# Sharing the level products of a bidirectional gated recurrence between its two directions, and moving three steps of the norms

## The edit

The forward and the backward direction of one head now take their levels in turn (`unit_level`). Both write into one pair of tiles, one of queries and one of keys: at each level the forward direction fills one set of half blocks, the backward direction the other. One product of keys by queries for each block of 128 tokens serves both, and one masked copy, whose mask is the maximum of the two masks, takes both directions' entries. The tiles for mixed values go from three buffers to two pairs. In the norms, the low part of the last weight chunk goes from VectorE to GpSimd (layer norms only), VectorE centres its first tile after the variance and not before, and the low part of tile t is made two tiles behind y and not one. Some small tiles move to other places in memory.

```diff
@@ -163,8 +163,17 @@
             s = j % RAW
             dve.wait_ge(w.high, i * RAW + (w.c0 + j + 1))
+            if j == SPLIT:
+                dve.wait_ge(w.low, i * RAW + (w.c0 + j))
             nc.vector.tensor_tensor(w_lo[:, s % SPLIT, 0:w.cols], raw[:, s, 0:w.cols],
                                     w_hi[:, s % SPLIT, 0:w.cols].bitcast(F32), ALU.subtract).then_inc(w.low, 1)
+
+        def split_low_by_pool(pool, w, j):
+
+            pool.wait_ge(w.high, w.c0 + j + 1)
+            pool.wait_ge(w.low, w.c0 + j)
+            nc.gpsimd.tensor_tensor(w_lo[:, j, 0:w.cols], raw[:, j, 0:w.cols], w_hi[:, j, 0:w.cols].bitcast(F32),
+                                    ALU.subtract).then_inc(w.low, 1)
         def chunks(eng, n, body, first=0):
...
@@ -1365,12 +1374,9 @@
                 if self.kind == "ln":
                     dve.wait_ge(nm["mean_sq"], self.at("mean_sq", 0))
-                    self.centre(dve, BY_PE)
                     dve.wait_ge(nm["sum"], self.summed())
                     nc.vector.tensor_tensor(rstd[:, :], bank[7][:, :], rstd[:, :], ALU.subtract).then_inc(nm["var"], 1)
-                    if self.before:
-                        self.before.last_low(dve)
-                    for t in range(BY_PE + 1, EARLY):
+                    for t in range(BY_PE, EARLY):
                         self.centre(dve, t)
                 elif self.before:
...
@@ -1378,7 +1384,7 @@
                     for t in range(KD - 2, KD):
                         self.source.full_there(dve, t)
-                for t in range(KD + 1):
+                for t in range(KD + 2):
                     if t < KD:
                         if t >= 3 and self.kind != "final":
...
@@ -1400,8 +1406,8 @@
                         if t == 1:
                             self.centre(dve, EARLY)
-                    if t and self.right:
-                        v = t - 1
+                    if t >= 2 and self.right:
+                        v = t - 2
                         self.full_there(dve, v)
                         dve.wait_ge(nm["high"], self.at("high", v))
...
@@ -1412,6 +1418,8 @@
                 if self.kind == "final":
                     return
+                if self.kind == "ln":
+                    split_low_by_pool(pool, self.before.follow.w, SPLIT - 1)
                 for t in range(0, KD, 2):
                     pool.wait_ge(nm["y"], self.at("y", t))
...
@@ -1938,10 +1946,9 @@
         REGION = at
         kx, at = sb("gla_k", [P, 4, T], at=at)
-        mixed, at = sb("gla_mixed", [P, 3, T], at=at)
+        mixed, at = sb("gla_mixed", [P, 4, T], at=at)
         ksum, at = sb("gla_key_sum", [P, T], at=at)
         kds, at = sb("gla_keys_decayed", [P, 5 * P], at=at)
-        kd_tm, at = sb("gla_kd_tm", [P, 5, P], at=at)
         inside, at = sb("gla_inside", [P, T], at=at)
         LATE = at
...
@@ -1956,7 +1963,10 @@
         SLACK = KD * P * 4
         kc = [sb(f"gla_kc{s}", [P, LC], at=raw_at + s * CHUNK * 4 + SLACK)[0] for s in range(RAW)]
-        level_mask = [sb(f"gla_masks{d}", [P, LEVELS * P], U8, at=split_at + d * CHUNK * 4 + SLACK)[0] for d in range(2)]
+        level_mask, _ = sb("gla_masks", [P, LEVELS * P], U8, at=split_at + SLACK)
+        kd_tm, _ = sb("gla_kd_tm", [P, 3, P], at=split_at + CHUNK * 4 + SLACK)
+        kdc_tm, _ = sb("gla_kd_ctx_tm", [P, 2, P], at=split_at + 2 * CHUNK * 4 + SLACK)
+        assert 3 * P <= CHUNK - KD * P
         lbs, at = sb("gla_lb", [P, 6, U7], at=split_at + 3 * CHUNK * 4 + SLACK)
         gain_hg, at = sb("gla_gain", [P, 1], at=at)
...
@@ -2006,7 +2016,7 @@
         LOGS = {7: 0, 18: 1, 30: 2, 44: 3}
         GATES = {8: 1, 20: 2, 34: 3}
-        SCANS = {-1: 0, 2: 1, 12: 2, 15: 3, 25: 4, 28: 5, 39: 6, 42: 7}
+        SCANS = {-1: 0, 1: 1, 12: 2, 15: 3, 25: 4, 28: 5, 39: 6, 42: 7}
         def job(q):
...
@@ -2040,6 +2050,17 @@
             t = c * size + (size - 1 if u % 2 == 0 else 0)
             return slice(t, t + 1)
+
+        def unit_level(n):
+
+            hd, r = n // (2 * LEVELS), n % (2 * LEVELS)
+            return 2 * hd + r % 2, r // 2
+
+        def level_queries(m):
+            return mixed[:, 2 * (m % 2), :]
+
+        def level_keys(m):
+            return mixed[:, 2 * (m % 2) + 1, :]
         def halves(ap, u, n):
...
@@ -2166,16 +2187,16 @@
                 gates(0)
                 for n in range(JOBS):
-                    u, l = n // LEVELS, n % LEVELS
+                    u, l = unit_level(n)
                     pool.wait_ge(g["exp"], n + 1)
-                    if n >= 3:
-                        pool.wait_ge(g["level"], n - 2)
+                    if n >= 4 and n % 2 == 0:
+                        pool.wait_ge(g["level"], n // 2 - 1)
                     eq, ek, _ = halves(dec[:, n % 4, :], u, l)
-                    mq, mk, _ = halves(mixed[:, n % 3, :], u, l)
+                    mq, mk = halves(level_queries(n // 2), u, l)[0], halves(level_keys(n // 2), u, l)[1]
                     nc.gpsimd.tensor_tensor(mq, halves(hq(u // 2), u, l)[0], eq, ALU.mult)
                     nc.gpsimd.tensor_tensor(mk, halves(kx[:, u % 4, :], u, l)[1], ek, ALU.mult).then_inc(g["mult"], 1)
-                    if l == 2:
-                        to_end(u)
+                    if n % LEVELS == 2:
+                        to_end(n // LEVELS)
                     if n in GATES:
                         gates(GATES[n])
...
@@ -2243,7 +2264,7 @@
                     if half == 0 and u:
                         act.wait_ge(g["kv"], u)
-                    dst = kd_tm[:, 0:3, :] if half == 0 else kd_tm[:, 3:5, :]
+                    dst = kd_tm[:, :, :] if half == 0 else kdc_tm[:, :, :]
                     src = bank[5][:, 0:(3 - half) * P].rearrange("t (c k) -> t c k", c=3 - half)
                     nc.scalar.activation(dst, src, ACT.Copy).then_inc(g["turned_out"], 1)
...
@@ -2437,15 +2458,14 @@
                     nc.vector.tensor_tensor(since, hq(u // 2), since, ALU.mult).then_inc(g["state"], 1)
-                def select(n):
-                    u, l = n // LEVELS, n % LEVELS
-                    hd, d = u // 2, u % 2
-                    dve.wait_ge(g["level"], n + 1)
+                def select(m):
+                    hd, l = m // LEVELS, m % LEVELS
+                    dve.wait_ge(g["level"], m + 1)
                     dve.wait_ge(g["diag_out"], hd + 1)
-                    if n:
-                        dve.wait_ge(g["pred"], n)
-                    nc.vector.copy_predicated(aT[:, hd % 2, :, :], level_mask[d][:, l * P:(l + 1) * P].unsqueeze(1).to_broadcast([P, NB, P]),
-                                              bank[3 + n % 2][:, :].rearrange("s (c t) -> s c t", c=NB)).then_inc(g["pred"], 1)
+                    if m:
+                        dve.wait_ge(g["pred"], m)
+                    nc.vector.copy_predicated(aT[:, hd % 2, :, :], level_mask[:, l * P:(l + 1) * P].unsqueeze(1).to_broadcast([P, NB, P]),
+                                              bank[3 + m % 2][:, :].rearrange("s (c t) -> s c t", c=NB)).then_inc(g["pred"], 1)
                 def gla(n):
...
@@ -2457,8 +2477,8 @@
                     if u is not None:
                         states(u)
-                    if 3 <= n < JOBS + 3:
-                        select(n - 3)
+                    if 3 <= n < JOBS + 3 and n % 2 == 0:
+                        select(n // 2 - 2)
                     hd = due(n, 26, 2 * LEVELS, HG - 1)
                     if hd is not None:
...
@@ -2486,9 +2506,9 @@
                     if p == 0:
                         self.low(dve, 0, 0, True)
-                    if p in (2, 3):
+                    if p == 2:
                         dve.wait_ge(sec_par, 64)
-                        nc.vector.tensor_copy(level_mask[p - 2][:, :], masks_in[p - 2][:, :])
+                        nc.vector.tensor_tensor(level_mask[:, :], masks_in[0][:, :], masks_in[1][:, :], ALU.max)
                     if p - 1 in TURNS:
                         head_rope(TURNS[p - 1])
...
@@ -2588,13 +2608,13 @@
                         mm.then_inc(w.used, 1)
-                def level(n):
-                    pe.wait_ge(g["mult"], n + 1)
-                    if n >= 2:
-                        pe.wait_ge(g["pred"], n - 1)
-                    x = mixed[:, n % 3, :]
+                def level(m):
+                    pe.wait_ge(g["mult"], 2 * m + 2)
+                    if m >= 2:
+                        pe.wait_ge(g["pred"], m - 1)
                     for c in range(NB):
-                        mm = nc.tensor.matmul(bank[3 + n % 2][:, blk(c)], x[:, blk(c)], x[:, blk(c)], start=True, stop=True)
+                        mm = nc.tensor.matmul(bank[3 + m % 2][:, blk(c)], level_keys(m)[:, blk(c)], level_queries(m)[:, blk(c)],
+                                              start=True, stop=True)
                     mm.then_inc(g["level"], 1)
...
@@ -2623,7 +2643,7 @@
                         pe.wait_ge(g["state"], 5 * u)
                     for c in range(2):
```

(11 more changed lines are left out.)

## What the kernel has to compute

```python
def gla_chunked(q, k, v, logf, s0):
    ...
    def step(S, inp):
        qc, kc, vc, lf = inp
        b = jnp.cumsum(lf, axis=-2)
        diff = b[:, :, :, None, :] - b[:, :, None, :, :]
        decay = jnp.where(mask, jnp.exp(jnp.minimum(diff, 0.0)), 0.0)
        A = jnp.einsum('bhtk,bhsk,bhtsk->bhts', qc, kc, decay)
        o = jnp.einsum('bhts,bhsv->bhtv', A, vc) + jnp.einsum('bhtk,bhkv->bhtv', qc * jnp.exp(b), S)
        ...

def hgrn2_bidirectional(px, pc, lb_l, gain):
    ...
    ox_f, _ = gla_chunked(*hgrn2_prep(qx, ix, ffx, lb_l[0]), sc_f)
    ...
    ox_b, _ = gla_chunked(*map(flip, hgrn2_prep(qx, ix, fbx, lb_l[1])), sc_b)
    # readout uses ox_f + flip(ox_b)

def layer_norm(x, g, b=None):
    xf = x.astype(jnp.float32)
    mu = jnp.mean(xf, axis=-1, keepdims=True)
    xc = xf - mu
    var = jnp.mean(xc * xc, axis=-1, keepdims=True)
    y = xc * lax.rsqrt(var + LN_EPS) * g.astype(jnp.float32)
    if b is not None:
        y = y + b.astype(jnp.float32)
    return y.astype(x.dtype)
```

## Baseline

| | |
|---|---|
| time, median of 3 runs | 2078.27 us (2074.05 to 2079.64) |
| profiled execution | 2075.96 us, span 2074.3 us |
| TensorE busy | 1986.2 us, 96% |
| VectorE busy | 1235.6 us, 60% |
| ScalarE busy | 874.7 us, 42% |
| GpSimd busy | 367.7 us, 18% |
| mean granted TensorE clock | 0.989 of full speed |

### Profiler output for the unedited kernel

The page is one execution under the profiler, slowest core; times in us unless marked ns, Lnnn a source line. Parts: engine busy times, 40 slices in busy tenths (PEclk is TensorE's granted clock), DMA queues, the critical chain, the costliest instruction groups (busy, mean ns, idle before and its releaser), DMA issues. The chain is left out here.

```text
span 2074.3 us, 27304 instructions
## 1 busy us (share of the span) xinstructions
PE 1986.2 (96%) x9702; PEld 1597.9 (77%) x9702; DVE 1235.6 (60%) x1894; ACT 874.7 (42%) x1357; POOL 367.7 (18%) x412
## 2 busy tenths in 40 slices
PE   8999999999999899999999999899998899999998
PEld 6667576888888677678888886798876778888886
DVE  3687657888677556766565335678776553333333
ACT  4445725444412534444443226566447542222221
POOL 0043401011000010000000002677637610000000
PEclk9999999999999999999999999899999999999999
DMA  5511034666354322223333222111110023332321
GB/s 178 147 60 42 1 92 133 193 200 190 128 171 151 102 74 89 81 81 91 101 92 117 98 78 69 34 42 41 61 53 1 32 71 102 92 100 92 123 95 44
DMA packets 52780, 193.95 MB, mean 93 GB/s; under 512 B 5808, under 2 KB 8528, under 8 KB 52312
## 3 DMA queue, kind: packets, MB, share of 16 engines
q1 hardware_dynamic: 44824, 165.18, 25.4%
q0 software_dynamic: 7344, 27.27, 4.3%
q10 hardware_dynamic: 528, 0.40, 0.1%
HBM read 189.15 MB, written 3.68 MB: 93 GB/s over the span
## 5 line engine op out<-in xcount | busy, mean ns | idle before, releaser
L196 PE MATMUL psum<-xH,w_hi 128*128 128x512 f32 x1800 | 722.9, 402 | 39.4 <-DVE xL L1407 19.4
L196 PE MATMUL psum<-xH,w_lo 128*128 128x512 f32 x1800 | 706.2, 392 | 0.0
L196 PE MATMUL psum<-xL,w_hi 128*128 128x512 f32 x1800 | 706.1, 392 | 0.0
L166 DVE TENSOR_TENSOR w_lo<-w_raw,w_hi 128x1024 fp32r<-128x1024 f32 (+1 forms) x273 | 356.1, 1305 | 325.0 <-ACT w_hi L160 324.7
L160 ACT ACTIVATE w_hi<-w_raw 128x1024 fp32r<-128x1024 f32 (+1 forms) x273 | 303.3, 1111 | 416.6 <-PE psum L196 407.4
L196 PEld LDWEIGHTS psum<-xH,w_hi 128*128 128x128 f32 x1800 | 341.0, 189 | 136.2 <-DVE xL L1407 35.7
L196 PEld LDWEIGHTS psum<-xH,w_lo 128*128 128x128 f32 x1800 | 340.8, 189 | 72.8
L196 PEld LDWEIGHTS psum<-xL,w_hi 128*128 128x128 f32 x1800 | 341.1, 190 | 70.4 <-issue 3.1
L196 PE MATMUL psum<-hidH,w_hi 128*128 128x512 f32 x528 | 206.2, 391 | 0.0
L196 PE MATMUL psum<-hidH,w_lo 128*128 128x512 f32 x528 | 205.4, 389 | 0.0
L196 PE MATMUL psum<-hidL,w_hi 128*128 128x512 f32 x528 | 205.4, 389 | 0.0
(11 more groups left out here) (316 smaller groups left out, 2421.3 us busy)
## 6 DMA issues: line engine op xcount, KB each, us to landing
w_raw<-in_up SPq DMA_DIRECT2D x132, 512.0 KB, 3.5
w_raw<-in_down SPq DMA_DIRECT2D x48, 704.0 KB, 4.1
mod_raw<-in_mod POOLq DMA_DIRECT2D x48, 512.0 KB, 3.9
w_raw<-in_sb_in SPq DMA_DIRECT2D x26, 512.0 KB, 3.5
w_raw<-in_ev_in SPq DMA_DIRECT2D x23, 512.0 KB, 3.8
w_raw<-in_od_in SPq DMA_DIRECT2D x20, 512.0 KB, 3.5
w_raw<-in_ev_out SPq DMA_DIRECT2D x8, 512.0 KB, 3.5
w_raw<-in_od_out SPq DMA_DIRECT2D x8, 512.0 KB, 3.4
```

Source lines behind the costliest of these rows:

```text
L166: nc.vector.tensor_tensor(w_lo[:, s % SPLIT, 0:w.cols], raw[:, s, 0:w.cols], w_hi[:, s % SPLIT, 0:w.cols].bitcast(F32), ALU.subtract).then ...
L196: mm = nc.tensor.matmul(acc, a[:, slot % SPLIT, cut], b[:, k0 + k, :], start=start and n == 0, stop=stop and n == 2)
```

## A guess before measuring

TensorE was taken to set the recurrence's pace: 30 us of products less 8 us given back leave 22 us, plus 3 us in the norms, 25 us, from 2078.27 to about 2053 us, 8 times in 10 between 2041 and 2068.

## On the chip

New time over old: 0.9891, so faster.

The kernel after takes 2052.42 us (median of 4 runs, 2051.2 to 2055.28) against 2077.45 us for the kernel before in the same comparison: a ratio of 0.9891, 95% interval 0.9879 to 0.9903. Its profiled execution has a span of 2050.6 us. The ratio is estimated from all runs and is not the quotient of the two medians: here the quotient is 0.9880, a gain of 25.0 us, while the ratio says 22.6 us (interval 20.1 to 25.1).

What follows compares the result with a forecast made beforehand.

Steps and rivals of the forecast that it cites:

- TensorE is the path: In the recurrence TensorE, busy 50.00 and 48.63 of 50 us, sets the pace, so time taken from it shortens the run.
- room and no gain: In the recurrence VectorE loses 28 masked copies of 742 ns, 20.8 us, which was claimed to bring no gain.
- 30 us taken from TensorE: In the recurrence 28 level products in place of 56, at 1.08 us each, take away 30 us.
- 8 us given back because the other engines fall behind: In the recurrence GpSimd and VectorE fall behind in some stretches; 8 us were given back for this and the tail.
- 22 us were forecast: Recurrence and tail: the gain remaining from 30 us of products after 8 us given back.
- busy for 82% of the time: In the recurrence, if 50 us shrink to about 43.5, GpSimd's 35.5 us of work fill 82% of them.
- The tail: Where the heads' norms and rotations wait for one another; it shared the 8 us given back.
- The norms: 3 us forecast: Over all norms, 3 us gained: y begins earlier and later tiles wait less, though the first low part comes later.
- 0.7 us was said: In a layer norm, without VectorE's 1.22 us on the weight chunk ahead of it, the first y begins perhaps 0.7 us earlier.

## Review

### Why the prediction was right, and where three of its sizes were off

**The outcome.** About 2053 us was forecast, 25 us less than before, and 2052.4 us was measured. The part of the change in the recurrence alone gains 20 to 21 us (0.9898 of before), the part in the norms alone 5 to 5.6 us (0.9973). The main cause is that in the recurrence one product of keys by queries now serves both directions: 28 bursts fewer on TensorE, 0.89 us each, 24.9 us of its work. They are not the whole of it, and they are not paid out in full. Taken from the kernel before alone they brought 8 us; put back into the kernel after they cost 10 to 11 us. The new order of the work around them brings another 5 to 7 us with TensorE's work kept as it was. Measured one at a time the two add up to 13 to 15 us of the 20 to 21 us; the intervals are too wide to say whether together they bring more than apart. That the end fits the forecast to 1 us is in part luck: two terms of the sum were off by 5 us each, in opposite ways, and the norms by 2 to 3 us.

**TensorE is the path: right, though not for every us.** Making each of the 28 remaining products twice, with everything else of the kernel after, cost 10 to 11 us (2063.6 against 2052.4 us) for 24.9 us of work; the rest went into time in which TensorE had stood idle. Making each masked copy on VectorE twice cost nothing at the end (2052.8 us). So the halved copies are room and no gain, as forecast.

**30 us taken from TensorE: over-sized by 5.** The prediction divided the busy time of the level products, 60.4 us, by 56 and took 1.08 us each. A group's busy time includes the tail of each burst, and that tail runs beside the next instruction. The timeline of before shows one:

```profile
1363.05 1.05 PE L2597 MATMUL psum<-gla_mixed 128*128 128x128 f32 x8
1363.86 0.47 PE L196 MATMUL psum<-xH,w_hi 128*128 128x512 f32 x1
1364.17 0.39 PE L196 MATMUL psum<-xL,w_hi 128*128 128x512 f32 x1
1364.40 0.40 PE L196 MATMUL psum<-xH,w_lo 128*128 128x512 f32 x1
```

The burst lasts 1.05 us by its record, but the next matmul starts after 0.81 us. The one behind that follows 0.31 us later, where 0.23 us is usual, which adds 0.08 us: 0.89 us, or 24.9 us for 28. In the kernel after, with matmuls of the burst's own kind behind it, the next starts after 0.89 us (1357.39 to 1358.28 us), with no such delay behind. The Trainium skill, page "TensorE: Matmul & The Clock Gate", section "Part 2: What happens when you issue a matmul", says that the drain of one matmul overlaps the fill of the next, which is why the spacing and not the latency counts for a stream. The trace agrees: 0.81 us of spacing for 1.05 us of record.

**8 us given back because the other engines fall behind: the mechanism was right, the size was not.** Idle time of TensorE between the mixer's norm and its last level product rose by only 2.9 us, from 15.3 to 18.2 us. The two errors, 5 us too much taken and 5 us too much given back, cancelled by luck: 22 us were forecast and this stretch became 22.6 us shorter. GpSimd was said to become busy for 82% of the time; between 1350 and 1450 us it is busy for 75 and 76% (37.68 and 38.10 of 50 us), with VectorE at 80 and 82%. The missed term is that the change also takes away idle time that has nothing to do with how much TensorE multiplies. Taken alone from the kernel before, the same amount of product (two blocks of four left out everywhere) brought 8 us, with idle time up by 7.9 us to 23.2 us, about what the prediction gave back, and more time at half clock. And with TensorE's work made up to that of before, the new kernel still took 2063 to 2066 us in three versions (each product made twice; each product and each masked copy made twice; constant filler at the old places), 0.9940 to 0.9948 of before, with idle time of 7.5 to 8.8 us in place of 15.3 us. By the ratios that is 11 to 12.5 us less than before, of which 5.6 us are the norms' by the kernel with the norms' part alone, so 5 to 7 us are left for the order in the recurrence. With the clock taken out of the one trace of each kernel, the products are worth 16.0 us of the stretch from the side of before (266.3 to 250.3) and 13.7 us from the side of after (259.1 to 245.4), and all else in the change 7.2 and 4.9 us. With the norms of before, the second of these is 2.8 us (250.3 to 247.5), so each of these figures can be off by 2 us or more.

**Which part of the order does that** is only narrowed down. In the kernel before, a fourth tile of mixed values alone (1.0003) and the directions in turn alone (1.0004) do nothing; both together were not run. The place of the product does nothing (2062.9 against 2063.6 us), and the copies nothing that the intervals tell apart (2065.6 against 2063.6 us). TensorE's waits in this stretch of the kernel before were (us in total, times, longest):

```profile
PE psum L2597 <- POOL gla_mixed L2176: 5.1, 2, 4.9
PE psum L196 <- DVE xL L1407: 3.6, 5, 1.3
PE psum L2616 <- ACT gla_kd_tm L2248: 2.7, 2, 1.4
PE psum L2609 <- ACT gla_v_tm L2256: 2.3, 1, 2.3
PE psum L2694 <- ACT sb_hT L2313: 1.4, 1, 1.4
```

With each product of the kernel after made twice, TensorE has the same work and waits for GpSimd's mixed values nearly as long, 4.6 us. What went are the waits for ScalarE: 2.7 us for the decayed keys (`gla_kd_tm`) and 1.4 us in the heads' rotation are gone, and 2.3 us for the values (`gla_v_tm`) became 0.5 us. Another 1.1 us went at the first tiles behind the norm (3.6 to 2.5 us), where in that trace the clock was at half. Why ScalarE's copies come in time in the new order no run shows. An obvious candidate is that the engines hand over once for two jobs. VectorE does stop for a level in fewer places, 33 before, 18 in the kernel after and 23 with each product made twice; but the time of these stops went from 50.8 to 35.1 us in one and to 64.9 us in the other, and no kernel had the single handover alone. It is not shown.

**Who holds TensorE up now.** The longest wait of the kernel after, 5.71 us for GpSimd's mixed values, ends at 1335.5 us, and there GpSimd is the full engine: 9.92 of the 10 us from 1330 us, VectorE 6.87 us. Groups of waits of 3.5 us in all follow near 1385 and 1435 us, with VectorE busy for 9.9 to 10.0 of 10 us. VectorE and GpSimd also slow each other. In the trace of before a difference of 256 columns took 0.39 us while GpSimd stood still, and 1.07 us beside two products of GpSimd:

```profile
1404.39 1.25 POOL L2175 TENSOR_TENSOR gla_mixed<-sb_hT 128x256 f32<-128x256 f32 x1
1404.85 1.07 DVE L2424 TENSOR_TENSOR sb_hT<-sb_hT 128x256 f32<-128x256 f32 x1
1405.61 1.01 POOL L2176 TENSOR_TENSOR gla_mixed<-gla_k,sb_hT 128x256 f32<-128x256 f32 x1
...
1411.58 0.39 DVE L2424 TENSOR_TENSOR sb_hT<-sb_hT 128x256 f32<-128x256 f32 x1
```

The Trainium skill, page "SBUF — State Buffer", section "SBUF: two separate sides", names the reason for such pairs: a VectorE operation with two inputs in SBUF and a GpSimd operation that reads SBUF take turns on a shared port. The trace agrees in direction, 0.39 against 1.07 us; no run here varied it alone.

**The tail gave nothing back.** The prediction's 8 us were also for the tail, where the heads' norms and rotations wait for one another. The gain was still 22.6 us when the attention's first exponential began (297.2 us after the norm before, 274.6 us now), so they cost nothing. The kernel after lost 3.5 us against before only behind that point. Eleven profiled kernels have this part unchanged, from that exponential to the next norm, and it took 134.9 to 139.5 us: 135 us in the two with nothing lost to the clock, about 136 us with 1.7 us lost (as before), about 138 us with 3.4 us, and 139.5 us with 5.1 us (the kernel after). So the 3.5 us are the clock's scatter and not the change.

**The norms: 3 us forecast, 5 to 5.6 measured with this part alone.** How much of that the whole change keeps is not resolved: whole and recurrence's part differ by 1.5 us in ratio (0.9891 and 0.9898) and by 5 us by medians against their own chips. The first y moved forward by 0.83 us where 0.7 us was said. The rest was under-sized: with y ahead of the low parts, ScalarE waits less for y between tiles of the third layer norm (2.9 in place of 4.8 us), and the last low part there starts 13.0 us after the norm's exponential in place of 14.5 us. That exponential itself comes 0.3 us sooner after the weight chunk's rounding began (1.92 in place of 2.22 us). In the trace of the kernel after about 1.7 us is lost again after the first and the third norm and after the second mixer's, where TensorE starts, stops for the second tile and falls to half clock:

```profile
312.62:330.00 17.38, 15.04 (x50) 9.91 (x49) 13.25 (x21) 12.72 (x17) 10.13 (x9) 0.90 0.30 99
```

That is the stretch after the first norm in the kernel after; before, its clock was 1.00 and TensorE was busy for 13.81 us of it. This too comes and goes: with the norms' part alone TensorE stopped for the same 1.79 us behind the second mixer's norm, and the clock did not fall there.

### What to carry to other kernels

Price a burst that is to be removed by how much later the instructions behind it run, from start to start, and not from merged busy time. On an engine that looks 97% full a removed piece is still not paid out in full: taking 25 us of products alone from this kernel brought 8 us, because its suppliers were nearly as full around each new head; look at the fullest 10 us and not at the mean of 50. When work for two jobs is merged, count what the new order does to the engine's other waits too: with TensorE's work kept equal its idle time halved, from 15.3 to 7.6 us, and nearly all of that was in waits for something else than the merged products' operands.

### What was not expected of the hardware

A gap in TensorE's work can cost more than its length. In the kernel before, the granted clock fell to half speed inside a gap of 2.29 us (before 1313.7 us) and inside one of 4.91 us (before 1346.4 us), and stayed there when TensorE worked again:

```profile
1310.00:1320.00 10.00, 7.54 (x28) 6.19 (x28) 6.18 (x11) 5.25 (x10) 6.79 (x9) 0.66 0.09 35
...
1340.00:1350.00 10.00, 5.09 (x27) 4.47 (x27) 6.73 (x9) 5.84 (x10) 9.92 (x13) 0.68 0.00 1
```

Each fall was worth up to 3.4 us of clock. They come and go between kernels with the same work there: the kernel with a fourth tile had the same gap of 2.29 us and no fall at it. It was 4.8 us shorter in this stretch in its profile (268.3 against 273.1 us), 5.1 us less were lost to the clock, and its median was that of before (1.0003). A difference of 5 us in one trace of this kernel is therefore no finding until the clock is taken out or the runs are timed.
